# Decayed attention levels with half the query columns and two PSUM banks, and convolution taps moved behind the decayed keys

## The edit

Levels 1 to 7 pass only the queries of the second blocks as the moving operand, 64 columns of each tile, gathered by a strided view; eight such products fill one bank, so a level takes two banks. The masked copy takes a bank at a time, 512 entries, into the matching columns of `attb`. Level 0 stays as it was. The stationary operand stays at 128 columns. The taps at places 15 and 16 go from 8 and 8 to 5 and 3; place 17 keeps 4; place 18 goes from 6 to 8, places 19 to 21 from 8 to 9; three more are left for the `ya` tiles and behind them.

```diff
-CONV_STEPS = [0] * 8 + [8] * 8 + [8, 4, 6] + [8] * 3 + [6] * 8 + [3, 8]
-STAGE_BANKS = {"att": 4, "vt": 4, ...}
+CONV_STEPS = [0] * 8 + [8] * 7 + [5, 3, 4, 8] + [9] * 3 + [6] * 8 + [3, 8]
+ATT_BANKS = [4] + 7 * [2]
+STAGE_BANKS = {"vt": 4, ...}
...
+        def second_half(buf, n):
+            m = SPANS[n - 1]
+            return buf.rearrange("p (n a m) -> p n a m", a=2, m=m)[:, :, 1, :]
...
-                for b in range(4):
+                width = P if n == 0 else P // 2
+                for b in range(ATT_BANKS[n]):
                     ps = open_use(("att", l, n, b))
-                    for s in range(4):
-                        hd, c = divmod(4 * b + s, NCH)
+                    for s in range(HC // ATT_BANKS[n]):
+                        hd, c = divmod(HC // ATT_BANKS[n] * b + s, NCH)
                         tok = slice(c * CH, (c + 1) * CH)
-                        a, w = (K, Q) if n == 0 else (as_kt(Xb[n % 2]), as_kt(Xb[n % 2]))
-                        ins = mm(ps[:, s * P:(s + 1) * P], a[:, hd, tok], w[:, hd, tok])
+                        if n == 0:
+                            pair = K[:, hd, tok], Q[:, hd, tok]
+                        else:
+                            both = as_kt(Xb[n % 2])[:, hd, tok]
+                            pair = both, second_half(both, n)
+                        ins = mm(ps[:, s * width:(s + 1) * width], *pair)
...
-                    for b in range(4):
+                    if n > 0:
+                        own_read(("att", l, n - 1, ATT_BANKS[n - 1] - 1))
+                    for b in range(ATT_BANKS[n]):
                         name = ("att", l, n, b)
                         ps = await_use(dve, name)
-                        if n > 0:
-                            own_read(("att", l, n - 1, b))
-                        ins = dve.copy_predicated(attb[:, 4 * b:4 * b + 4, :], ...)
+                        if n == 0:
+                            ins = dve.copy_predicated(attb[:, 4 * b:4 * b + 4, :], ...)   # as before
+                        else:
+                            m = SPANS[n - 1]
+                            nb = P // (2 * m)
+                            out = attb[:, 8 * b:8 * b + 8, :].rearrange("p h (n a m) -> p h n a m", a=2, m=m)[:, :, :, 1, :]
+                            ins = dve.copy_predicated(out, bc(second_half(masks[:, n, :], n), 1, [P, 8, nb, m]),
+                                                      ps[:, :].rearrange("p (h n m) -> p h n m", h=8, m=m))
                         freed(ins, name)
```

More of the change, by code:

```diff
@@ L60 @@
 STAGES[30].append(("hs",))
-CONV_STEPS = [0] * 8 + [8] * 8 + [8, 4, 6] + [8] * 3 + [6] * 8 + [3, 8]
-STAGE_BANKS = {"att": 4, "vt": 4, "kt": 4, "s0": 2, "o": 4, "s1": 2, "kvs": 1, "kv": 4, "os": 1, "ot": 1, "hn": 1, "hs": 1}
+CONV_STEPS = [0] * 8 + [8] * 7 + [5, 3, 4, 8] + [9] * 3 + [6] * 8 + [3, 8]
+ATT_BANKS = [4] + 7 * [2]
+STAGE_BANKS = {"vt": 4, "kt": 4, "s0": 2, "o": 4, "s1": 2, "kvs": 1, "kv": 4, "os": 1, "ot": 1, "hn": 1, "hs": 1}
 MU_AFTER, VAR_AFTER = 1, 3
@@ L128, in psum_order @@
             for stage in STAGES.get(r, ()):
-                out += [(stage[0], l) + stage[1:] + (b,) for b in range(STAGE_BANKS[stage[0]])]
+                count = ATT_BANKS[stage[1]] if stage[0] == "att" else STAGE_BANKS[stage[0]]
+                out += [(stage[0], l) + stage[1:] + (b,) for b in range(count)]
         out += [("ya", l, t) for t in range(KT)]
@@ L1487, in level_operands @@
                     if n >= 3:
-                        dve.wait_ge(psum_full, USE[("att", l, n - 2, 3)] + 1)
+                        dve.wait_ge(psum_full, USE[("att", l, n - 2, ATT_BANKS[n - 2] - 1)] + 1)
                     dve.wait_ge(s_exp, 8 * l + n)
@@ L1524, in levels @@
                         level_exponents(n + 1)
-                    for b in range(4):
+                    if n > 0:
+                        own_read(("att", l, n - 1, ATT_BANKS[n - 1] - 1))
+                    for b in range(ATT_BANKS[n]):
                         name = ("att", l, n, b)
                         ps = await_use(dve, name)
-                        if n > 0:
-                            own_read(("att", l, n - 1, b))
-                        ins = dve.copy_predicated(attb[:, 4 * b:4 * b + 4, :], bc(masks[:, n, :], 1, [P, 4, P]),
-                                                  ps[:, :].rearrange("p (a n) -> p a n", a=4))
+                        if n == 0:
+                            ins = dve.copy_predicated(attb[:, 4 * b:4 * b + 4, :], bc(masks[:, n, :], 1, [P, 4, P]),
+                                                      ps[:, :].rearrange("p (a n) -> p a n", a=4))
+                        else:
[4 more added lines that the diff above has]
+                                                      ps[:, :].rearrange("p (h n m) -> p h n m", h=8, m=m))
                         freed(ins, name)
```

## What the kernel has to compute

```python
b = jnp.cumsum(lb, axis=2)                              # log decay, summed over the tokens
diff = b[:, :, :, None, :] - b[:, :, None, :, :]
decay = jnp.where(causal, jnp.exp(jnp.where(causal, diff, 0.0)), 0.0)
att = jnp.einsum('bhtk,bhsk,bhtsk->bhts', qb, kb, decay)
o_intra = jnp.einsum('bhts,bhsv->bhtv', att, vb)
S_new = jnp.exp(b_last)[..., None] * S + jnp.einsum(
    'bhsk,bhsv->bhkv', kb * jnp.exp(b_last[:, :, None, :] - b), vb)
```

## Baseline

| what | value |
|---|---|
| median of three runs (lowest, highest) | 2012.21 us (2011.79, 2012.82) |
| the profiled execution: its own time, its span | 2014.7 us, 2012.9 us |
| PE, DVE, ACT busy share of the span | 93%, 69%, 48% |
| chain that ended last | PE 78%, DVE 17% |
| DVE taps, x480 of the form with an accumulator | 209.2 us busy, 509 ns mean |
| DVE copies of the levels, x64 | 714 / 728 / 743 ns (least, median, most) |
| layer 0, 205 to 220 us: PE, DVE busy | 15.00, 14.96 us |
| layer 0, 235 to 250 us: PE, DVE busy; granted clock | 8.34, 14.83 us; 0.92 |
| layer 0, 250 to 265 us: granted clock | 0.85 |
| layer 0, 265 to 280 us: granted clock | 1.00 |
| layer 1, 895 to 910 us: PE, DVE busy; granted clock | 8.36, 15.00 us; 0.88 |
| layer 1, 910 to 925 us: granted clock | 0.89 |

### Its profile

How to read it: one execution, slowest core, us unless ns; L and a number is a source line. 1 busy time by engine, 2 the same in 40 slices (tenths; PEclk the granted TensorE clock), 3 DMA queues, 4 the chain that set the end, 5 groups by cost and what they waited for, 6 DMA issues and landing times.

```text
span 2012.9 us, 27952 instructions
## 1 busy us (share of the span) xinstructions
PE 1869.5 (93%) x10607; PEld 1579.6 (78%) x10607; DVE 1387.4 (69%) x1969; ACT 968.6 (48%) x966; POOL 49.2 (2%) x67
## 2 busy tenths in 40 slices
PE   5999899887999979999988789999999999999996
PEld 2898787676889979878777668888888888888885
DVE  2547979414546364697951469898989798989896
ACT  3334343202334154333411257676767676767674
POOL 2000110000000000011000000000000000000000
PEclk8999999998999989999999889999999999999998
DMA  8564554332876434555433349898989798989892
GB/s 341 212 228 168 190 214 169 107 126 90 304 275 231 168 108 164 181 197 182 185 105 105 126 162 370 325 365 323 359 322 364 293 361 329 363 323 356 330 364 108
DMA packets 66772, 482.70 MB, mean 240 GB/s; under 512 B 7552, under 2 KB 7552, under 8 KB 8768
## 3 DMA queue, kind: packets, MB, share of 16 engines
q1 hardware_dynamic: 63360, 458.76, 61.0%
q10 hardware_dynamic: 2592, 17.83, 2.3%
q0 software_dynamic: 672, 4.18, 0.6%
HBM read 468.00 MB, written 12.73 MB: 239 GB/s over the span
## 4 chain that ended last, share of the span: by engine, by line
PE 78%; DVE 17%; issue 2%; ACT 1%; DMA 1%; DVEq 0%; SPq 0%; ACTq 0%
PE bank L496 77%; DVE big L1514 9%; DMA ring<-in_stream 1%; PE bank L834 1%; DVE big L1572 1%; DVE attb L1530 1%; DVE qkv L1572 0%; DVE attb L1572 0%; ACT big L1136 0%; DVE h L1417 0%; DVE h L1419 0%; PE bank L594 0%; DVE tmp L1491 0%; DVE qkv L1583 0%; DVE tmp L1492 0%
## 5 line engine op out<-in xcount | busy, mean ns | idle before, releaser
L1366 DVE TENSOR_TENSOR w_lo<-ring,w_hi 128x2048 fp32r<-128x2048 f32 x266 | 597.4, 2289 | 71.4 <-ACT w_hi L916 68.6
L916 ACT ACTIVATE w_hi<-ring 128x2048 fp32r<-128x2048 f32 x266 | 498.4, 1917 | 38.4 <-PE bank L496 38.3
L496 PE MATMUL bank<-h,ring 128*128 128x264 f32 x1280 | 296.3, 389 | 0.1
L496 PE MATMUL bank<-w_hi,tok_hi 128*128 128x512 f32 x704 | 281.5, 400 | 3.7 <-issue 2.8
L496 PEld LDWEIGHTS bank<-h,ring 128*128 128x128 f32 x1280 | 241.4, 191 | 50.2 <-issue 7.7
L496 PE MATMUL bank<-w_lo,tok_hi 128*128 128x512 f32 x704 | 276.2, 392 | 0.0
L496 PE MATMUL bank<-w_hi,tok_lo 128*128 128x512 f32 x704 | 275.7, 392 | 0.0
L496 PE MATMUL bank<-big_r 128*128 128x264 f32 x736 | 216.1, 294 | 32.1 <-DVE ring_lo L1376 20.1
L496 PE MATMUL bank<-big_r,ring_lo 128*128 128x264 f32 x736 | 211.7, 288 | 0.0
L1514 DVE SCALAR_TENSOR_TENSOR big<-ubuf,par,big 128x256 f32<-128x256 f32 x480 | 209.2, 509 | 2.0 <-DVE scratch L1340 1.7
L1376 DVE TENSOR_TENSOR ring_lo<-ring,big_r 128x2048 fp32r<-128x2048 f32 x57 | 130.3, 2290 | 81.8 <-ACT big_r L928 81.4
(11 more groups left out here) (275 smaller groups left out, 2443.0 us busy)
## 6 DMA issues: line engine op xcount, KB each, us to landing
ring<-in_moe SPq DMA_DIRECT2D x266, 1024.0 KB, 6.8
ring<-in_stream SPq DMA_DIRECT2D x169, 1024.0 KB, 4.9
big<-in_state_h ACTq DMA_DIRECT2D x4, 1024.0 KB, 4.8
out_hs<-big ACTq DMA_DIRECT2D x4, 1024.0 KB, 4.8
attb<-in_state_h ACTq DMA_DIRECT2D x2, 1024.0 KB, 4.8
qkv<-in_state_h ACTq DMA_DIRECT2D x2, 1024.0 KB, 8.1
out_hs<-attb ACTq DMA_DIRECT2D x2, 1024.0 KB, 5.3
out_hs<-qkv ACTq DMA_DIRECT2D x2, 1024.0 KB, 4.3
```

Source lines behind the costliest of these rows:

```text
L496: return nc.tensor.matmul(out, lhsT, rhs, start=start, stop=stop)
L916: act.activation(w_hi[:, n % SPLIT_RING, :], ring[:, at % RING, :], ACT.Copy).then_inc(m_hi, 1)
L1366: dve.tensor_tensor(w_lo[:, n % SPLIT_RING, :], ring[:, at % RING, :], w_hi[:, n % SPLIT_RING, :].bitcast(fp32), ALU.subtract).then_inc(m_ ...
```

## Expected

TensorE paces until the fourth level, VectorE until the decayed keys, TensorE to the final state, then VectorE's taps. Decayed keys 7.7 us earlier, plus 2 for clock, less 1.6, leave 8 a layer, 16 in all: 1996 us, 8 in 10 between 1989 and 2004.

## Measured

Change in run time: -0.34%.

| what | before | after |
|---|---|---|
| median (lowest, highest) of six runs each, in turn | 2012.51 us (2009.54, 2015.11) | 2005.44 us (2003.69, 2008.09) |
| ratio to before, 95% interval | | 0.9966 (0.9953 to 0.9979) |
| the profiled execution: its own time, its span | 2014.7 us, 2012.9 us | 2008.09 us, 2006.4 us |

The kernel is 7 us faster (4.2 to 9.5 us by the interval), where 16 us were forecast; the time lies outside the range that was given.

A forecast was written before the change was run, and what follows sets the result against it.

The forecast's parts named there:

- a level falls from 3.7 to 3.2 us on TensorE, 1.8 us before VectorE takes the lead: TensorE's levels of 32 passes: 36-column passes start every 0.10 us; seven levels give about 3 us a layer, 1.8 counting early.
- VectorE drops two of four copies a level, about 1 us, over three levels 3 us: VectorE's masked copies over the last three levels: halving their number brings the decayed keys 3 us earlier a layer.
- the strongest way to the other side that was named: Small-block copies with strided output and mask run at a third speed, 1.5 us more a bank, ending near 2016 us.
- some of the 16 taps' 10.62 us is held up by something else, which I expect to stay: VectorE before the decayed keys: eight taps leave at 0.40 us each, saving 3.2 us; the hold-up stays.
- a short wait should keep the clock, 2 us more: TensorE's 16 passes behind the decayed keys' wait took 3.67 us, normally 2.03; a wait about 2 us restores that.
- one tap beside it and three at the end give back 1.6 us: Taps moved beside the final state and to the end cost 1.6 us a layer, leaving 8 us gained.
- 8.0 (called 7.7): Decayed keys earlier a layer: 1.8 from TensorE's levels, 3 from VectorE's copies, 3.2 from taps, given as about 7.7 us.

## Looking back

### Why the prediction was wrong

**The main cause.** The change is worth 7 us where 16 were forecast, and it is mostly the moved taps; the smaller levels brought next to nothing. The moved taps, put alone into the kernel before, give a ratio of 0.9975 (0.9965 to 0.9984) and bring the decayed keys' transposes 3.2 us earlier a layer. The smaller levels alone give 0.9991 (0.9980 to 1.0002) and bring them 0.55 us earlier. The forecast had given the levels 4.8 us a layer, 1.8 on TensorE and 3 on VectorE. This is the term that failed, in both of its halves.

**The step "a level falls from 3.7 to 3.2 us on TensorE, 1.8 us before VectorE takes the lead".** It gave nothing: the round from level to level was 11.88 or 11.89 us before and after. The reason given was the right one, that loading the 128 stationary columns sets the pace; the size was wrong. A pass is one of the two instructions of a float32 matmul. The 0.10 us for one was taken from the start of a group of 8 to the start of the next, 0.81 us, and these starts are too uncertain for so short a group. The loads of the same two groups start 1.00 us apart, and that group with the 16 passes behind it takes 2.77 us, 0.115 each. The groups of 32 say 0.113 us with 64 moving columns and 0.115 with 128, and their 32 loads take 3.65 us in both kernels. (Seven levels at the half microsecond forecast would also have been 3.5 us, not 3.) With 64 stationary columns in the changed kernel, the other products left out, a level fell to 2.08 us, 0.065 a pass, the round to 10.32 us, and the kernel to 1998.36 us (ratio 0.9934, 0.9920 to 0.9948). The decayed keys came 4.6 us earlier a layer. So the time of TensorE's levels lay on the stationary side, which the change had left at 128.

The Trainium skill, "TensorE: Matmul & The Clock Gate", section "LDWEIGHTS (loading the stationary operand)", puts a load at about its number of columns over 1.2, in ns, an estimate of 107 ns for 128 columns and 53 for 64. The trace comes near it at 128 columns, with 113 ns a pass, and is 12 ns above it at 64, with 65 ns.

**The step "VectorE drops two of four copies a level, about 1 us, over three levels 3 us".** It gave about 0.55 us in all, for three reasons, one behind the other:

- ScalarE. The copies stand between the subtractions of the next level and the products that need their exponential, and ScalarE's 1.91 us runs beside them. At the level with blocks of 4 tokens two copies took 1.31 us together in place of 2.56 for four, and VectorE then waited 0.82 us. The products started 2.13 us after the copies did, in place of 2.46: some 0.3 us of the 1.25 us saved is kept, and no cheaper copy could add to it.
- The strided destination. At blocks of 2 and 1 tokens a copy took 1.23 us, not 0.66. This was the strongest way to the other side that was named, at triple the time; it came, at double. (1.5 us more on each of the six banks of the last three levels would be 18 us for both layers, which against 16 gained ends near 2014 us and not 2016.) With copies that write contiguous columns at these two levels (entries land in wrong places) the transposes came only 0.17 us earlier a layer: the stride costs little here, since two other limits stand right behind it.
- GpSimd. Behind the last level, blocks of 1 token, no exponential is waited for, but GpSimd's work on the sample convolution state holds VectorE. Its first copy started 0.95 or 0.96 us behind the start of that level's copies, whatever they cost, and the subtraction behind them ended 2.2 us after it each time, wherever it had started. With the contiguous copies the subtraction took 3.77 in place of 2.74 us (2.31 with GpSimd's work moved away), and from the start of that level's copies to the product of the decayed keys it stayed at 12.58 us (12.59 with the change as it is).

**The step "some of the 16 taps' 10.62 us is held up by something else, which I expect to stay".** Right: 8 taps took 7.47 us, 3.15 us less, and what holds them is GpSimd. Of the 8, one took 4.69 us, from just ahead of GpSimd's product of 3.98 us until it had ended. With GpSimd's work started only after the decayed keys the 8 taps took 3.26 us, TensorE's wait went to nothing, and the kernel took 2000.76 us (ratio to before 0.9951, 0.9934 to 0.9968; the change as it is gave 0.9966, and the two intervals overlap). It was seen as a number in the row and not followed to the engine that caused it.

**The step "a short wait should keep the clock, 2 us more".** Half right. Behind waits of 2.96 and 2.94 us the 16 transposes took 1.97 us in layer 0 and 2.52 us in layer 1, and the granted clock of the 9 us from their start was 1.00, which is 2.4 GHz, and 0.81 (before, behind waits of 6.66 and 6.64 us, 0.75 and 0.69). From them to the final state it was 21.62 and 23.30 us, against 23.83 and 24.34 before. So the profiled execution got 2.2 and 1.0 us. A wait of 3 us does not settle the clock either way: with the contiguous copies the layer that waited 2.79 us took 23.30 us, and the one that waited 2.77 us took 21.62. With no wait both layers took 21.56 us.

**The step "one tap beside it and three at the end give back 1.6 us".** Right: from the final state to the mean over the taps' result it is 97.31 us in place of 95.72.

**The sum.** Forecast a layer: 8.0 (called 7.7) + 2 - 1.6, about 8 us. Measured in the trace: 3.7 + 2.2 or 1.0 - 1.6, 4.3 and 3.2 us. The direction was right, the size half: of the 8.0, the 3.2 of the taps came and 0.55 of the levels' 4.8.

### What to carry to other kernels

Before halving one operand of a matmul, ask which one sets its pace: with short moving operands it was the stationary one here (0.113 us a pass with 64 moving columns, 0.115 with 128, 0.065 with half the stationary ones), and the groups of many passes, not of few, tell the price of one. Before counting an operation's saving, look at what the next operation on that engine waits for by the other engines' timelines, since work that fills a wait is free and saves nothing when it goes. A group whose mean is far above its usual time (10.62 us for 16 taps at 0.40) names a cost that can be had by moving the other engine's work; here one added wait on GpSimd brought the decayed keys 3.1 us earlier a layer, where the smaller levels had brought 0.55. The hold itself does not go away: it moved to taps that VectorE made in time when it would have been idle.

### What the runs showed of the hardware

- A float32 pass with 128 stationary columns took 0.113 us with 64 moving columns and 0.115 with 128; with 64 stationary ones and 64 moving ones 0.065 us.
- A masked copy of 512 float32 from PSUM took 0.66 us each (two in 1.31) where the destination in SBUF came in runs of 4 elements or flat, and 1.23 us in runs of 2 out of 4 or 1 out of 2. The stride of the byte mask did not matter. The Trainium skill, "SBUF — State Buffer", section "Door 1: The DMA port swizzle (why `[64,N]` ≈ `[32,N]`)", has two hits on each 16-byte line as enough for full bandwidth. Runs of 2 out of 4 float32 make two hits a line, and here the copy doubled: for this operation's destination the measurement differs, and decides.
- VectorE operations with two SBUF inputs were held until GpSimd's had ended: one tap of 0.40 us took 4.69 us across a product of 3.98 us, and it shows as one long operation, not as a wait. With 64 stationary keys it was GpSimd that waited, in both layers: its first copy, 1.84 us in the changed kernel, took 5.2 us, and the subtraction beside it its usual 2.31 and 2.30 us; what decides who waits no run here shows. The masked copies, with one SBUF input and one in PSUM, were not lengthened: two took 2.47 us beside GpSimd's first copy and 2.46 us without it. The Trainium skill, "SBUF — State Buffer", section "SBUF: two separate sides", calls the port pair that the two engines share an exclusive lock for the whole instruction; the trace agrees.
